# Order of the compressed attention branch and three waits in a two-layer decoder kernel

### What does this kernel compute?

```python
def masked_softmax(logits, mask):
    p = jax.nn.softmax(jnp.where(mask, logits, NEG_INF), axis=-1)
    return p * mask

# nsa_mixer, for each block of queries; 8 heads of 64
        s_c = (jnp.einsum('btgrd,bngd->bgrtn', qb, k_cmp).astype(jnp.float32) * scale
               + rel_bias(t[:, None] - cmp_end[None, :], tab_g))
        p_c = masked_softmax(s_c, cmp_end[None, :] <= t[:, None])
        o_c = jnp.einsum('bgrtn,bngd->btgrd', p_c.astype(v_cmp.dtype), v_cmp)
...
        o = g[..., 0:1] * o_c + g[..., 1:2] * o_s + g[..., 2:3] * o_w

def mem_xattn(h, m, wq, wkv, wo):
...
    s = jnp.einsum('bshd,bmhd->bhsm', q, k).astype(jnp.float32) * X_DH ** -0.5
    p = jax.nn.softmax(s, axis=-1)
    o = jnp.einsum('bhsm,bmhd->bshd', p.astype(v.dtype), v)
    return o.reshape(B, S, X_HEADS * X_DH) @ wo
```

### What was edited?

The compressed group of each pair of NSA heads goes from third to first place. With it go the tables of GpSimd's splits, the waits of the first group, the loading of bias strips (now also in a step of a compressed group), and which product opens the accumulation of an output. GpSimd's wait for the last scaling, ahead of the later units of the output projection, is dropped in both quad attentions and both cross-attentions. In the cross-attentions TensorE's wait for the last value rows goes from the first transpose to the end of the step before.

```diff
--- before.py
+++ after.py
@@ -63,8 +63,8 @@
 Q_TURN, Q_OUT, Q_LEAVE = 2, 3, 4
 QB_LOGIT, QB_TURN = (0, 1, 2), (5, 6, 7)
 N_SETS, SET, Q_RING = 3, 2 * (NT + 1) * P, 8
-EV_Q = {1: 2, 3: 3, 4: 4, 5: 5, 6: 6, 8: 7, 9: 8, 10: 9, 11: 10, 13: 11, 16: 12, 18: 13, 20: 14, 21: 15}
-EV_W = {14: (0, 0), 15: (0, 1), 19: (0, 2), 22: (1, 0), 23: (1, 1), 24: (1, 2)}
+EV_Q = {1: 2, 2: 3, 3: 4, 4: 5, 6: 6, 7: 7, 8: 8, 9: 9, 11: 10, 12: 11, 17: 12, 18: 13, 20: 14, 21: 15}
+EV_W = {13: (0, 0), 14: (0, 1), 16: (0, 2), 19: (1, 0), 22: (1, 1), 23: (1, 2)}
 OD_W = {1: (0, 0), 2: (0, 1), 3: (0, 2), 4: (1, 0), 5: (1, 1), 6: (1, 2)}
 SECOND_RSQRT = {(4, 1): 1, (4, 2): 1, (5, 0): 1, (5, 1): 1, (5, 2): 2, (6, 0): 1, (6, 1): 1, (6, 2): 2}
 LAST_RSQRT = {(6, 0): 2, (6, 1): 2, (6, 2): 2, (7, 0): 4}
@@ -127,8 +127,7 @@
 
     even = []
     for f in range(A_HEADS // 2):
-        quads = [(kind, f, short) for short in range(NT // 2) for kind in ("slc", "win")]
-        even += quads[:2] + [("cmp", f, None)] + quads[2:]
+        even += [("cmp", f, None)] + [(kind, f, short) for short in range(NT // 2) for kind in ("slc", "win")]
     even += [("dsa", 4 + p, short) for p in range(B_HEADS // 2) for short in range(NT // 2)]
     return {0: even, 3: [("mla", p, short) for p in range(C_HEADS // 2) for short in range(NT // 2)]}
 
@@ -854,7 +853,6 @@
                             pool.wait_ge(cmp_scaled, groups[s - 1]["n"] + 1)
                         pool.wait_ge(job_drained, groups[s]["drain0"] + 1)
                         hooks[s]()
-                pool.wait_ge(job_scaled, groups[-1]["scaled0"] + 4)
 
             def even_projection():
 
@@ -897,10 +895,7 @@
                     units(UNIT["od_out"], KC, 2)
                 units(UNIT[f"xkv{n}"], 2 * X_HEADS)
                 projection(f"xq{n}", X_HEADS, 2 + 4 * n)
-                units(UNIT[f"xo{n}"], 2)
-                phase = 1 if n == 0 else 4
-                pool.wait_ge(scaled, JOB0[phase] + len(JOBS[phase]))
-                units(UNIT[f"xo{n}"], KC // 2, 2)
+                units(UNIT[f"xo{n}"], KC // 2)
             ffn(7, 3)
 
             for half, t in enumerate(HALF):
@@ -1165,8 +1160,6 @@
                     if not info["turns"]:
                         return
                     t, prob = info["turn"], probs_of(phase, s)
-                    if phase in (1, 4) and s == 0:
-                        pe.wait_ge(rows_done, V_ROWS["xv0" if phase == 1 else "xv1"] + X_HEADS)
                     pe.wait_ge(scaled, j + 1)
                     if t >= infos[0]["turn"] + 2:
                         pe.wait_ge(probT_copied, t - 1)
@@ -1211,9 +1204,11 @@
                 def logits(s):
                     g = groups[s]
                     if g["kind"] == "cmp":
-                        if g["f"] == 0:
+                        if s == 0:
                             pe.wait_ge(rows_done, V_ROWS["ev_v"] + 2 + 2)
-                        pe.wait_ge(job_drained, g["drained"][0])
+                            pe.wait_ge(chunk_out, CHUNK["ev_in"] + EV_IN - 2)
+                        else:
+                            pe.wait_ge(job_drained, g["drained"][0])
                         for i in range(NT):
                             mm = pe.matmul(bank[QB_LOGIT[0]][:, 2 * GC * i:2 * GC * i + 2 * GC],
                                            ev[:, QA + g["f"], P * i:P * i + P], kc[:], start=i == 0, stop=i == NT - 1,
@@ -1228,7 +1223,7 @@
                         pe.wait_ge(mask_done, NT - 1)
                     masked = []
                     for b, jobs in enumerate(g["banks"]):
-                        if phase == 0 and s == 0:
+                        if phase == 0 and s == 1 and b:
                             pe.wait_ge(chunk_out, CHUNK["ev_in"] + EV_IN - 2 + b)
                         if phase == 3 and s == 0:
                             k = (QB_LOGIT[b] - CHUNK["ukv"]) % R
@@ -1287,7 +1282,7 @@
                         pe.wait_ge(bank_copied[0], g["copied0"][0] + 1)
                         for i in range(NT):
                             mm = pe.matmul(to[:, P * i:P * i + P], (vc, vc_odd)[i % 2][:],
-                                           cmp_probT[:, P * (i // 2):P * (i // 2) + P], start=False, stop=False,
+                                           cmp_probT[:, P * (i // 2):P * (i // 2) + P], start=i == 0, stop=False,
                                            skip_group_check=True)
                         mm.then_inc(group_out, 1)
                         return
@@ -1420,6 +1415,8 @@
                         pe.wait_ge(rows_done, V_ROWS[f"xv{n}"] + h - 1)
                     pe.wait_ge(chunk_out, CHUNK[f"xkv{n}"] + X_HEADS + h + 1)
                     turn_rows(f"xv{n}", h, xkv[:, X_HEADS + h, :], MT)
+                    if h == X_HEADS - 1:
+                        pe.wait_ge(rows_done, V_ROWS[f"xv{n}"] + X_HEADS)
 
                 attention(1 if n == 0 else 4, {h: lambda h=h: value_rows(h) for h in range(X_HEADS)})
                 u0, c0 = UNIT[f"xo{n}"], CHUNK[f"xo{n}"]
@@ -1826,6 +1823,7 @@
                         exp(s, 3)
                     elif s < n:
                         cmp_exp(s)
+                        strips(s)
                     if Q_TURN <= s < n + Q_TURN:
                         copy(s - Q_TURN, 2)
                     if s in hooks:
```

### What did one profiled run look like?

One profiled execution on the slowest core, in us unless ns is written; L12 is line 12 of the kernel. 1 busy time (PEld: TensorE's weight loads), 2 busy tenths in 40 slices (PEclk: granted clock), 3 DMA queues, 4 the chain that ended last, 5 costly groups with the idle time before them and its releaser, 6 DMA issues.

```text
span 2201.7 us, 32312 instructions
## 1 busy us (share of the span) xinstructions
PE 2166.4 (98%) x11594; PEld 1827.7 (83%) x11594; DVE 1091.4 (50%) x2173; ACT 532.1 (24%) x1234; POOL 1376.6 (63%) x878
## 2 busy tenths in 40 slices
PE   8999999999999999999999999999999999999997
PEld 6888889787888988888898888888777988888886
DVE  5544303699846565551066554026466457555312
ACT  4111002417824511110040000014355344111000
POOL 6666666675267576666677666656424847666664
PEclk9999999999999999999999999999999999999998
DMA  6433333320133133333323333323212412333331
GB/s 232 162 95 95 90 97 101 120 68 21 59 116 96 58 106 95 95 92 97 98 79 106 100 98 88 97 91 103 64 43 89 123 58 86 97 95 95 90 100 50
DMA packets 62414, 206.11 MB, mean 94 GB/s; under 512 B 6831, under 2 KB 9263, under 8 KB 61924
## 3 DMA queue, kind: packets, MB, share of 16 engines
q1 hardware_dynamic: 55168, 187.79, 28.3%
q10 hardware_dynamic: 7140, 16.90, 2.3%
HBM read 201.98 MB, written 8.70 MB: 96 GB/s over the span
## 4 chain that ended last, share of the span: by engine, by line
PE 89%; DVE 6%; POOL 2%; ACT 2%; issue 1%; DMA 0%; ACTq 0%; POOLq 0%; DVEq 0%
PE bank L921 27%; PE bank L922 27%; PE bank L923 27%; PE bank L1305 1%; PE bank L1276 1%; DVE top L2425 1%; PE bank L1161 1%; PE bank L1244 1%; PE bank L1193 1%; POOL w_lo L703 1%; POOL sq_sum L742 1%; PE bank L949 1%; PE bank L1176 1%; ACT ev_sets L1778 0%; PE bank L973 0%
## 5 line engine op out<-in xcount | busy, mean ns | idle before, releaser
L703 POOL TENSOR_TENSOR w_lo<-w_raw,w_hi 128x1024 fp32r<-128x1024 f32 (+1 forms) x354 | 855.5, 2417 | 29.5
L921 PE MATMUL bank<-h_hi,w_hi 128*128 128x512 f32 (+1 forms) x2136 | 800.3, 375 | 1.4 <-DVE h_lo L2127 0.9
L922 PE MATMUL bank<-h_lo,w_hi 128*128 128x512 f32 (+1 forms) x2136 | 793.5, 371 | 0.0
L923 PE MATMUL bank<-h_hi,w_lo 128*128 128x512 f32 (+1 forms) x2136 | 793.4, 371 | 0.0
L701 POOL TENSOR_SCALAR w_hi<-w_raw 128x1024 fp32r<-128x1024 f32 (+1 forms) x354 | 373.6, 1055 | 637.8 <-PE bank L923 400.1
L921 PEld LDWEIGHTS bank<-h_hi,w_hi 128*128 128x128 f32 x2136 | 405.2, 190 | 74.8 <-issue 4.4
L923 PEld LDWEIGHTS bank<-h_hi,w_lo 128*128 128x128 f32 x2136 | 405.0, 190 | 69.1
L922 PEld LDWEIGHTS bank<-h_lo,w_hi 128*128 128x128 f32 x2136 | 405.3, 190 | 67.0
L921 PE MATMUL bank<-act_hi,w_hi 128*128 128x512 f32 (+1 forms) x792 | 290.0, 366 | 0.0
L922 PE MATMUL bank<-act_lo,w_hi 128*128 128x512 f32 (+1 forms) x792 | 289.4, 365 | 0.0
L923 PE MATMUL bank<-act_hi,w_lo 128*128 128x512 f32 (+1 forms) x792 | 289.4, 365 | 0.0
(11 more groups left out here) (302 smaller groups left out, 2157.2 us busy)
## 6 DMA issues: line engine op xcount, KB each, us to landing
w_raw<-in_w_up SPq DMA_DIRECT2D x176, 512.0 KB, 3.6
w_raw<-in_w_down SPq DMA_DIRECT2D x64, 448.0 KB, 3.3
w_raw<-in_w_down SPq DMA_DIRECT2D x32, 512.0 KB, 3.6
w_raw<-in_w_ev_in SPq DMA_DIRECT2D x19, 512.0 KB, 3.6
w_raw<-in_w_xkv SPq DMA_DIRECT2D x16, 512.0 KB, 3.6
w_raw<-in_w_od_in SPq DMA_DIRECT2D x16, 512.0 KB, 3.5
bias_line_rows<-bias_lines ACTq DMA_DIRECT2D x1, 6400.0 KB
ev_strip<-bias_line_rows ACTq DMA_DIRECT2D x16, 256.0 KB, 3.1
```

Of the source, the lines that this page charges most:

```text
L703: pool.tensor_tensor(w_lo[j][:, 0:cols], raw[j][:, 0:cols], w_hi[j][:, 0:cols].bitcast(F32), ALU.subtract).then_inc(split_done, 1)
L921: pe.matmul(out, w_hi[j][:, w], hi, start=first, stop=False)
L922: pe.matmul(out, w_hi[j][:, w], lo, start=False, stop=False)
L923: return pe.matmul(out, w_lo[j][:, w], hi, start=False, stop=last)
```

### What were the times without the change?

| | |
|---|---|
| median of 3 runs | 2203.5 us (2202.57 to 2203.86) |
| the profiled execution | 2203.5 us, span 2201.7 us |
| TensorE busy | 2166.4 us (98%) |
| VectorE busy | 1091.4 us (50%) |
| ScalarE busy | 532.1 us (24%) |
| GpSimd busy | 1376.6 us (63%) |
| chain of waits, by engine | TensorE 89%, VectorE 6%, GpSimd 2%, ScalarE 2% |
| GpSimd idle before a weight split, ended by the last scaling | 17.4 us (even), 7.5 us (MLA), 36.0 us (both cross-attentions) |
| mean granted TensorE clock | 0.994 |

### What did the forecast say?

The loop from the logits through VectorE and ScalarE back to the transposes was taken to bound the attention stages. Terms -1 - 1 + 0.6 + 3 + 2 = +3.6 us on 2203.5 gave 2207.1 us, range 2201 to 2213 us.

### Faster or slower?

The kernel now needs 0.63% more time.

The changed kernel takes 2217.05 us (median of 4 runs, 2216.55 to 2217.83) against 2203.59 us: 13.5 us more, ratio 1.0063, 95% interval 1.0051 to 1.0075.

A forecast was written before the change was run, and what follows sets the result against it.

The forecast's parts named there:

- A GpSimd instruction slows the scaling: In the attention softmax: a GpSimd subtraction slows VectorE's scaling; four took 1.93 us beside one of 1.28 us, 1.27 us alone.
- The size of a collision: In all four attention stages: a blocked scaling loses up to 2.4 us; 1.5 us per cross stage, 1 us per quad tail.
- The term for the even attention and MLA (2 us): In the two quad tails: weight splits landing inside the softmax lose 1 us each, entered as +2 in the sum.
- The slack behind it: In the attention pipelines: slack hiding all collisions, with the fill 3 us shorter, was the strongest opposite case, about 2199 us.
- The new order gains 1 us: At the even stage's start: a light compressed group going ahead shortens the fill, work per engine unchanged; 1 us gained.
- Early splits gain 1 us: In GpSimd's former idle stretches: having weight splits early gains at most 1 us in all, at the square sums.
- The moved value-row wait, 0.3 us a stage: In the cross stages: the last value-row wait moves ahead of one logit, about 0.3 us lost in each.

### Why the direction was right and the size wrong

The kernel became 13.5 us slower (ratio 1.0063); 3.6 us slower, with a range up to 2213 us, had been predicted, and the likeliest outcome (0.54) was put at no change beyond 0.2%. The main cause is that GpSimd no longer waits for the last scaling of an attention stage before it goes on splitting weights. Two splits (four GpSimd instructions of 1.04 to 2.42 us) now run while VectorE scales probabilities, and VectorE is held up by them. With all these waits put back and the rest of the change kept, 2.9 us of the loss were left. With only the waits of the even attention and of the latent attention (MLA) dropped from the kernel before, it took 9.1 us more; with only those of the cross-attentions, 5.8 us more. These parts and the 2.9 us add up to more than 13.5 us, and their intervals are wide enough for that. The traces are the better measure: of the 14.7 us between the two profiled executions, 2.3, 2.1, 5.0 and 2.1 us were lost in the four places where splits ran early (end of the even attention, first cross-attention, MLA, second cross-attention), together 11.5 us.

- **A GpSimd instruction slows the scaling: right.** In the changed kernel four scalings of 128x256 in MLA took 7.08 us, against 1.28 us in the kernel before and 1.27 us in the changed kernel with the waits put back. The kernel before with all waits kept and only spare GpSimd instructions added in MLA and the cross-attentions took 7.16 us for them and 12.4 us more in all (9.3 us of it, by the trace, in these stages), so that there it is GpSimd's being busy, and neither the weights nor the ring nor the transfers, that does it. For the end of the even attention this was not tested by spare work.
- **The size of a collision: the step that failed.** It had been put at one blocked scaling of up to 2.4 us, of which 1 us would be lost at the end of the even attention, 1 us in MLA and 1.5 us in each cross-attention: 5 us in all, where the traces show 11.5. The term for the even attention and MLA (2 us) is the one that failed most: it measured 7.3 us. In MLA VectorE's four scalings of a group follow one another, and GpSimd's instructions do too. Each time one scaling finished, the next GpSimd instruction had begun, and the next scaling waited for the whole of it: the four scalings spanned the four instructions (1.06 + 2.35 + 1.08 + 2.34 us). The delay there is not one GpSimd instruction but the sum of all four. At the end of the even attention four scalings took 5.06 us against 1.27 us, and in a cross-attention three took 1.12, 0.60 and 1.99 us against 0.35 us each. MLA lost 5.0 us, the end of the even attention 2.3 us, a cross-attention 2.1 us.
- **The slack behind it: overrated.** The prediction let the pipeline absorb more than half of a blocked scaling. In MLA the transposes on TensorE stand right behind the scalings: TensorE waited for them three times, 3.0 us in all, and was busy 7.03 us of 10, where it had no wait at all before.
- **The clock: left out.** TensorE's granted clock fell to its lower level (1.2 of 2.4 GHz) right behind the new stalls, at the start of the even attention (mean 0.75 over 6 us, 1.00 before) and in MLA (0.95 and 0.88 in two stretches of 10 us). Over the run the mean went from 0.994 to 0.992. In MLA that cost about 1.7 us of the 5.0, by an estimate from these two means. At the start of the even attention it cost little: with the waits put back the clock stayed at 1.00 there, and 1.7 us were lost against 2.3 us. Another 1.6 us between 1800 and 1850 us, where no work changed, goes with more time at the lower level too: the mean over 15 us there was 0.77, and 0.89 in the stretch of the kernel before that answers to it.
- **The new order gains 1 us: wrong in sign.** The compressed group goes first and uses the bank of PSUM that the next group's first logits need, so TensorE waits 1.8 us for its drain. The changed kernel lost 2.3 us in the first four fifths of the even attention. With only the new order the even attention lost 2.4 us in the trace; the time, ratio 1.0009 (0.9999 to 1.0019), does not tell that from no change. That the shared bank is the whole of it was not shown.
- **Early splits gain 1 us: wrong.** They put GpSimd nowhere: after the early splits of the even attention it waited 25.96 us for TensorE to free a slot. From the first cross-attention to MLA the changed kernel stayed 6.1 to 6.2 us behind and made nothing good.
- **The moved value-row wait, 0.3 us a stage: about right.** In the changed kernel with GpSimd's waits back and this one still moved, each cross-attention lost 0.5 us; with it undone too, nothing.

The Trainium skill, "SBUF — State Buffer", section "Who interferes with whom", says that VectorE and GpSimd share a pair of ports, that a `tensor_scalar` in a two-port mode contends for it, and that "Whoever issues first gets the shared pair for the whole instruction; the other **fully blocks**". The traces agree: scalings of 0.35 us took up to 2.52 us, and ended 0.15 to 0.22 us after the GpSimd instruction beside them. The same section says that an instruction with at most one SBUF input, outside these modes, doesn't contend. The traces agree on this as well: the drains, which read PSUM and one bias, kept their 0.40 to 0.69 us beside GpSimd.

### What carries over to other kernels?

Before work on GpSimd is let into an idle stretch, look at which VectorE instructions run there and in what form: count every GpSimd instruction in it at its full length against every run of scalings that TensorE is waiting for, not one collision. The price can be read before anything is changed. In the feed-forward part of the kernel before, VectorE has 88 instructions of the same kind as the scalings, and they take 2177 ns on average:

```profile
L2200 DVE TENSOR_SCALAR act_hi<-up 128x512 f32 (+1 forms) x88 | 191.6, 2177 | 11.8 <-DVE up L2198 11.2
```

The four of them with no GpSimd instruction beside them took 0.43 us; the other 84 took 1.16 to 2.51 us. Ask too whether the work can go on after that; here GpSimd was bound by slots that TensorE frees, so starting two splits earlier could win nothing. And where a stall of TensorE appears, add what the clock may take behind it: about 1.7 us in MLA, 0.6 us at the start of the even attention.

### What was unexpected of the hardware?

In MLA the hand-over between the two engines is strictly by turns, and only one of them pays: GpSimd's own instructions kept their length (1.06 to 1.08 and 2.34 to 2.35 us) while four scalings went from 1.28 to 7.08 us. At the end of the even attention it is less strict: one scaling of 0.27 us got through between two GpSimd instructions, and the next short GpSimd instruction took 1.22 us.

TensorE's clock fell to its lower level behind short waits: one of 1.8 us at the start of the even attention (mean 0.75 over 497 to 503 us), and three of 3.0 us in all in MLA (0.88 over the 10 us behind them). It does not always do so. With the same 1.8 us wait at the start of the even attention, the clock fell in the kernel with only the new order (mean 0.83 over the 20 us from 500 us) and stayed at 1.00 in the changed kernel with GpSimd's waits put back. The first lost 2.4 us there, the second 1.7 us. In places where nothing was changed, about 1600 to 1645 us and 1800 to 1850 us, the traces of these kernels differ from that of the kernel before by up to 1.6 us, with more or less time at the lower clock. A difference of that size between two traces, in such a place, says nothing of an edit.
